# Loading an expert's gate and up weights whole, after all gate and up steps, in a mixture-of-experts encoder block on one core

**Trace summary.** How to read it: one execution, slowest core, us unless ns; L and a number is a source line. 1 busy time by engine, 2 the same in 40 slices (tenths; PEclk the granted TensorE clock), 3 DMA queues, 4 the chain that set the end, 5 groups by cost and what they waited for, 6 DMA issues and landing times.

```text
span 1116.6 us, 11875 instructions
## 1 busy us (share of the span) xinstructions
PE 916.1 (82%) x3990; PEld 468.6 (42%) x3990; DVE 438.9 (39%) x596; ACT 247.6 (22%) x527; POOL 238.8 (21%) x297
## 2 busy tenths in 40 slices
PE   6998998999899979994699988788777677787950
PEld 3443664466456536753333333333332232333320
DVE  1563897499669867955211100100100100001005
ACT  3115324422432243221111110110110110101101
POOL 1020532153224324410111111111111111011016
PEclk9999999999999989997799998999999999899885
DMA  9520202020200080049598999999999999999925
GB/s 291 187 75 1 76 1 76 0 75 0 75 0 0 0 306 1 1 189 410 190 391 329 385 390 408 395 385 408 397 389 401 396 390 408 392 391 410 386 87 219
DMA packets 76025, 260.00 MB, mean 233 GB/s; under 512 B 13344, under 2 KB 46368, under 8 KB 55136
## 3 DMA queue, kind: packets, MB, share of 16 engines
q1 hardware_dynamic: 70560, 246.30, 57.9%
q0 software_dynamic: 5440, 13.38, 3.9%
HBM read 251.26 MB, written 12.85 MB: 237 GB/s over the span
## 4 chain that ended last, share of the span: by engine, by line
PE 42%; DMA 31%; DVE 14%; issue 5%; ACT 5%; POOL 1%; SPq 1%; DVEq 0%; POOLq 0%; ACTq 0%
DMA ring<-in_w_up 29%; PE ps L1533 14%; PE ps L1290 9%; PE ps L1299 5%; DVE sg L730 4%; PE ps L1425 4%; PE ps L1553 3%; PE ps L1383 2%; DVE square L750 1%; DVE picked L776 1%; ACT probs L1110 1%; PE ps L1338 1%; PE ps L1368 1%; PE ps L1348 1%; DVE qe L820 1%
## 5 line engine op out<-in xcount | busy, mean ns | idle before, releaser
L1533 PE MATMUL ps<-ring,xT 128*64 128x512 f32 x1024 | 237.8, 619 | 62.5 <-DMA ring<-in_w_up 61.7
L1290 PE MATMUL ps<-w_sb,hT 128*128 128x512 f32 x512 | 234.0, 605 | 3.9 <-DMA w_sb<-in_w_in 3.1
L1533 PEld LDWEIGHTS ps<-ring,xT 128*64 128x64 f32 x1024 | 85.5, 142 | 213.2 <-issue 212.4
L1553 PE MATMUL ps<-ring,hidT 128*64 128x512 f32 x512 | 134.8, 675 | 17.8 <-ACT hidT L1234 17.8
L1290 PEld LDWEIGHTS ps<-w_sb,hT 128*128 128x128 f32 x512 | 96.9, 194 | 117.3 <-issue 108.3
L1022 DVE SCALAR_TENSOR_TENSOR hid<-ps,wslot,sl 64x512 f32<-64x512 f32 x33 | 25.0, 756 | 305.2 <-ACT sl L1231 305.2
L644 POOL DMA_INDIRECT pair_rows<-ysb,idx_s x33 | 30.3, 918 | 443.1 <-DVE ysb L1027 425.5
L599 POOL TENSOR_TENSOR ke<-decay,turned 128x896 f32<-128x896 f32 x32 | 69.4, 2169 | 147.2 <-ACT decay L1132 147.2
L1027 DVE COPY ysb<-ps 64x512 f32<-64x512 f32 x33 | 22.9, 693 | 186.2 <-PE ps L1553 186.2
L1231 ACT ACTIVATE sl<-ps 64x512 f32<-64x512 f32 x33 | 19.4, 588 | 284.1 <-PE ps L1533 284.1
L1553 PEld LDWEIGHTS ps<-ring,hidT 128*64 128x64 f32 x512 | 41.1, 154 | 87.6 <-issue 76.6
(11 more groups left out here) (196 smaller groups left out, 979.9 us busy)
## 6 DMA issues: line engine op xcount, KB each, us to landing
ring<-in_w_gate SPq DMA_DIRECT2D x64, 1024.0 KB, 22.1
ring<-in_w_up SPq DMA_DIRECT2D x64, 1024.0 KB, 24.2
ring<-in_w_down SPq DMA_DIRECT2D x32, 2048.0 KB, 23.4
w_sb<-in_w_in SPq DMA_DIRECT2D x64, 256.0 KB, 4.5
w_sb<-in_w_out SPq DMA_DIRECT2D x8, 512.0 KB, 7.4
y_pairs<-pair_rows SPq DMA_DIRECT2D x8, 512.0 KB, 7.4
x_sb<-in_x SPq DMA_DIRECT2D x4, 512.0 KB, 6.0
extra_gate<-in_w_gate SPq DMA_DIRECT2D x1, 2048.0 KB, 10.7
```

Source lines behind the costliest of these rows:

```text
L1290: ins = pe.matmul(ps[:, j % 2, :], hT[:, k, j * P:(j + 1) * P], w_sb[:, (2 * k + n) * 512:(2 * k + n + 1) * 512], start=k == 0, stop=k == ...
L1533: ins = pe.matmul(ps[n * CAP:(n + 1) * CAP, 2 + p, :], xT[p][:, k, :], tensor[:, at + k * F:at + (k + 1) * F], start=k == 0, stop=k == NK - 1)
L1553: ins = pe.matmul(ps[n * CAP:(n + 1) * CAP, 6 + p, :], hidT[p][:, k, :], tensor[:, at + k * D + n * 512:at + k * D + (n + 1) * 512], start ...
```

**Old kernel.**

| what | value |
|---|---|
| device time, median of 3 | 1116.43 us |
| span of the profiled execution | 1116.6 us |
| PE busy over the span | 916.1 us (82%) |
| HBM read over the span | 251.26 MB |
| share of the chain that ended last: DMA `ring<-in_w_up` | 29% |
| share of the same chain: PE L1533 (gate and up) | 14% |
| DMA share and rate, 700 to 800 us | 1.02, 395 GB/s |
| DMA share and rate, 900 to 1000 us | 1.01, 400 GB/s |
| start of gate and up of blocks 1, 2, 3 on PE | 559.08, 572.39, 585.68 us |
| issue to landing, medians: gate half (1 MB), up half (1 MB), down (2 MB) | 22.1, 24.2, 23.4 us |

**Computes.**

```python
h_res = h_res + mix
h_res = h_res + hier_moe(rmsnorm(h_res, g_ffn), w_gr, b_gr, w_er, b_er, w_gate, w_up, w_down)
return rmsnorm(h_res, g_final)

# in hier_moe, for each group gi
a = jnp.einsum('nd,edf->nef', xt, w_gate[gi])
u = jnp.einsum('nd,edf->nef', xt, w_up[gi])
hid = jax.nn.silu(a) * u * combine[:, gi, :, None]
y = y + jnp.einsum('nef,efd->nd', hid, w_down[gi])
```

**Modification.** The loads of gate and up are issued as one transfer of 2 MB each, and a refill of them waits until all 8 gate and up steps of the block that used the buffer are done. The signal after 4 steps is gone, and so are the first-half loads that waited on it. Each of the 128 partition rows of such a transfer is 16 KB in place of 8 KB. The two first fills (experts 0 and 1) are whole too.

```diff
-            def load_in(q, e, half):
-
-                at = half * (NK // 2) * F
-                sp.dma_start(ring[q][:, at:at + NK // 2 * F], w_gate[e][:, at:at + NK // 2 * F]).then_inc(gate_in[q], 16)
-                sp.dma_start(ring[q][:, NK * F + at:NK * F + at + NK // 2 * F],
-                             w_up[e][:, at:at + NK // 2 * F]).then_inc(up_in[q], 16)
+            def load_in(q, e):
+
+                sp.dma_start(ring[q][:, 0:NK * F], w_gate[e]).then_inc(gate_in[q], 16)
+                sp.dma_start(ring[q][:, NK * F:2 * NK * F], w_up[e]).then_inc(up_in[q], 16)
...
             def refill(q, e, done):
 
-                sp.wait_ge(gate_up_half, done)
-                load_in(q, e, 0)
                 sp.wait_ge(gate_up, done)
-                load_in(q, e, 1)
+                load_in(q, e)
                 sp.wait_ge(down_done, done)
                 load_down(q, e)
...
                         ins = pe.matmul(ps[n * CAP:(n + 1) * CAP, 2 + p, :], xT[p][:, k, :],
                                         tensor[:, at + k * F:at + (k + 1) * F], start=k == 0, stop=k == NK - 1)
-                    if k == NK // 2 - 1:
-                        ins.then_inc(gate_up_half, 1)
                 ins.then_inc(gate_up, 1)
...
-                        ((gate_in[q], 32 * turn), (up_in[q], 32 * turn), (down_in[q], 16 * turn)))
+                        ((gate_in[q], 16 * turn), (up_in[q], 16 * turn), (down_in[q], 16 * turn)))
```

More of the change, by code:

```diff
@@ L368, in encoder_block @@
         xT_sb = sem("xT_sb")
-        gate_up_half = sem("gate_up_half")
         gate_up = sem("gate_up")
@@ L488, in _ @@
             sp.wait_ge(cat_a, H)
-            for half in range(2):
-                load_in(0, 0, half)
+            load_in(0, 0)
             load_down(0, 0)
             sp.wait_ge(mixed, 2 * NT)
-            for half in range(2):
-                load_in(1, 1, half)
+            load_in(1, 1)
             sp.wait_ge(residual, NT)
```

**Predicted.** The prediction took the weight stream to bound the kernel from about 591 us to the expert stage's end. Only the late restart behind block 3 counted: 1116.4 + 3.4 = 1119.8 us, range 1116.5 to 1122.5.

**Effect.** About level: a run takes 0.36% more time than it did.

The changed kernel takes 1119.59 us, the median of 13 runs (1117.01 to 1123.32), against 1115.63 us of the kernel before in the same comparison (13 runs, 1113.77 to 1118.0). The ratio is 1.0036 with a 95% interval of 1.0024 to 1.0047: 4.0 us slower. The profiled execution has a span of 1119.1 us.

What follows compares the result with a forecast made beforehand.

Steps and rivals of the forecast that it cites:

- 3.4 us of late restart: Behind block 3, the stream for block 5 starts 3.4 us later, and this reaches the end: 1116.4 + 3.4 us.
- From about 591 us the weight stream bounds the kernel, and in its steady part the later issue is free.: To the expert stage's end, blocks take 17.15 us each; issuing 3.4 us later leaves over 10 us queued, at no cost.
- The delay of the first refill, for expert 3, is absorbed by the idle time before the refill of expert 5 and must not be added.: Block 3's refill moves from 549.25 to 552.68 us; a gap of about 3 us vanishes in idle time before 589 us.
- The refill behind block 3 meets an empty queue and carries the cost.: Loads for blocks 3 and 4 finish near 587 us, DMA share falls to 0.06; the next refill's delay reaches the end.
- It costs the full 3.4 us.: Issue behind block 3 moves from 589.31 to 592.72 us; everything behind is bound by bytes, so 3.4 us reach the end.
- Rows of 16 KB in place of 8 KB move at about the same rate.: In the weight stream, 8 KB rows ran at 422 GB/s, 16 KB rows at 449 GB/s; no cost was forecast.
- the way to another outcome: Longer rows speed 480 us of stream by 1.5%, giving back 7 us: 1113 us; faster by over 0.2% had chance 0.09.

**Why the time came out where it did, step by step.**

The measured cost, 4.0 us (ratio 1.0036), has two parts, and the main one is the larger transfers themselves, not the later issue. With whole loads, but the one critical refill put back to halves and its early moment, the kernel took 1120.05 us against 1116.89 us, ratio 1.0029 (1.0012 to 1.0046) or 3.2 us. With the later issue everywhere but loads still in halves it was at 1.0025 and 1.0006 in two comparisons on different chips, 1.7 us on average. Added up they give 4.9 us, where the whole change measured 4.0, 6.7 and 5.8 us (ratios 1.0036, 1.0060 and 1.0052); the intervals of the parts are 1 to 2 us wide to either side, so the shares are rough. But the larger transfers are the larger part on both chips: beside the late issue in halves the changed kernel was 4.05 and 5.35 us slower, and the late issue in halves was 1.89 us above and 0.16 us below the kernel before, all by medians.

The prediction put 1119.8 us on one cause, 3.4 us of late restart. That the total is close to the measurement is luck: one term was taken about twice too high, another was left out, and the two errors nearly cancel.

- **From about 591 us the weight stream bounds the kernel, and in its steady part the later issue is free.** Held. With late issue everywhere but behind block 3 the kernel took 1115.80 us against 1116.25 us (ratio 1.0001, interval 0.9987 to 1.0015). The queue is some 20 us deep there (issue to landing 21 to 26 us), and 3.4 us less of lead are not felt.
- **The delay of the first refill, for expert 3, is absorbed by the idle time before the refill of expert 5 and must not be added.** Held: the same run had that refill late too.
- **The refill behind block 3 meets an empty queue and carries the cost.** Held for the cost of the late issue: with that one refill late and all others early the kernel took 1117.32 us, ratio 1.0017. It doesn't hold for the whole cost: with whole loads and this refill early 3.2 us remained.
- **It costs the full 3.4 us.** This term was mis-sized: 1.9 us with that refill alone late, 1.7 us with all of them late. The moment of issue did move by 3.4 us. But in the kernel before a gather of 0.26 MB, issued in the same instant as the first half of the weights (589.28 and 589.31 us), moved amid the weights at 593 to 597 us, where 1.14 MB of weights went through in place of some 1.6 MB; that is about 1.2 us of transfer, an estimate from the rate just behind. Issued later, the weights find the gather done in the idle stretch. Block 7, the first that waits for its weights, starts only 1.2 to 1.5 us later with every refill late, and 0.7 us later with this one alone. The gather accounts for about 1.2 us of what was saved, and the rest is open. What counts is the work that the idle stretch still gets done, not its length.
- **Rows of 16 KB in place of 8 KB move at about the same rate.** This is the step that failed, and it hid the main cause: the larger transfers were put at no cost and cost about 3.2 us. It was read from two windows of 2 us (422 and 449 GB/s) whose neighbours scatter by 20%; that can't show a difference of half a per cent, and over 475 us of stream half a per cent is 2.4 us. From block 7 to block 32, the stretch that goes by the weights, the kernels with whole loads took 426.1 us on average (four profiles, 424.7 to 426.7), those with halves 424.4 us (five profiles, 422.8 to 425.8), with the same bytes moved. Counted from the start of the expert stage the last block started at 524.6 to 525.2 us against 521.0 to 523.6 us; two of the four whole profiles carry 1.6 to 1.9 us of lower clock on an early block in that. The stream thus has about half of the 3.2 us, and where the rest lies is not shown. The prediction did name the size of the rows as the way to another outcome, but with the sign turned: it had the longer rows speed the stream up by 1.5%.

In the table of "DMA: Bandwidth & Descriptors" of the Trainium skill, section Bandwidth, larger transfers are the faster ones, for transfers issued from GpSimd: 341 GB/s at 1 MB, 425 GB/s at 16 MB. No run here shows a gain of that kind: in this stream, queued 20 us deep, loading gate and up in 2 MB transfers was 0.4% slower than in 1 MB.

What is not shown is why larger transfers carry a little less. One thing changes visibly with them: the gathers that share the DMA engines take longer from issue to landing in the steady part, 10.4 us in place of 8.4, and the scatters 8.0 in place of 7.0 us. "DMA: Bandwidth & Descriptors" of the Trainium skill, section Queues, rings and completion order, says that each engine goes round its queues packet by packet; by that a short packet would wait longer behind a longer one, and the trace agrees in direction. But TensorE waited for weights and not for gathers, so this accounts for no time by itself. Row length and transfer size were not told apart either: the run meant for it cut the transfers by partitions and took some 1500 us.

Single profiles mislead at this size. The clock of TensorE dropped to its lower level (granted clock 0.50, 1.2 GHz) for a few us at differing moments. From the start of the last block to the end it took 48.2 to 48.5 us where no such stretch fell into it (gate and up 7.1 us, down 3.7 us) and 51.4 to 51.6 us where one fell on both products (8.8 and 5.2 us), in kernels of either kind; one profile with only gate and up at the lower clock (8.8 and 3.7 us) lies between, at 50.0 us. The profile of the kernel before had the slow tail and that of the changed kernel the fast one, so their spans differ by 2.5 us only, though the changed kernel's last block started 5.5 us later.

**What to carry to other kernels.**

- A later issue costs time only where the queue runs dry before it; find that place in the DMA share by 1 us windows, and count what the idle stretch still gets done (a gather here) before its length is taken for the cost.
- In a stream that bounds a kernel for hundreds of microseconds, a rate that differs by half a per cent weighs as much as a gap of microseconds. It can't be read from short windows: compare the starts of far-apart blocks over several profiles, or run the size alone.
- When a change does two things, time each alone even if the total agrees with the forecast; here the forecast of one cause fitted the sum of two by luck.

**What the runs showed of the hardware.**

- Loading each gate and up tile as two transfers of 64 partitions, in place of one of all 128, took the traffic from 397 to 235 GB/s and the weights alone from 373 to 224 GB/s (141.92 and 85.02 MB in 380 us), with the DMA engines as busy as before (share of the queue 96.4% against 93.8%), and the kernel from 1117 to some 1500 us. "SBUF — State Buffer" of the Trainium skill, section Door 1: The DMA port swizzle, has it that partitions 0 to 63 reach 8 of 16 ports and 64 to 127 the other 8; an estimate by that page gives such transfers, which go down the queue one behind the other, half the rate, and the weights as a whole, a third of which still covers all partitions, 60% of it. The trace agrees: 224 is 60% of 373.
- Whole gate and up transfers lengthened a gather's way from issue to landing from 8.4 to 10.4 us, with the DMA share at 1.00 to 1.01 in both kinds of kernel.
